# The order of the output projection's tiles, and where its four norms stand, in a fused decoder layer on eight cores

### What is the reference?

```
h = rms_norm(x, norm_mix)
proj = h @ w_in                       # q, k, v of MoBA; q, k, v, low rank, gate of GLA
o_a = moba_attention(...)             # 8 heads
o_g = rms_norm(gla_chunked(...), g_norm) * silu(rg)
x = x + concat([o_a, o_g]) @ w_out    # the output projection, and the residual
h = rms_norm(x, norm_xattn)
x = x + cross_attention(h, mem) @ w_xo
h = rms_norm(x, norm_mlp)
x = x + square(relu(h @ w_up)) @ w_down
out = rms_norm(x, norm_final)
```

### What was edited?

In the passes in which input projections follow (passes 1 to 7), the output projection goes through all four tiles with the first 512 columns of `w_out`, and then through all four tiles with the second 512. A tile's `norm1` stands behind its second half. Two of the four `norm2` stand inside the second half, the other two behind the second and the fourth `gp`. The output projection of the last group keeps its order. In TensorE's program the waits for the two inputs are made at the first `op` of each group, which is the same job as before.

```diff
+    def op_columns(ws, ci):
+
+        b = dict(s=ci // NG, g=ci % NG)
+        for c in range(2):
+            for t in range(TT):
+                P.add("op", bank=P.pool(), frees=("op.dve",), w=ws[c], t=t, c=c, **b)
+                if c:
+                    if t >= 2:
+                        norm2(1, HC, t - 2)
+                    norm1("op", b["s"], b["g"], t)
+
...
             ws = (P.slab("w_out", 0), P.slab("w_out", 512))
-            for _ in residual("op", ws, ci, 1):
-                pass
-            waits = [3]
+            if i < ngrp:
+                op_columns(ws, ci)
+                waits = [None, 2, None, 3]
+            else:
+                for _ in residual("op", ws, ci, 1):
+                    pass
+                waits = [3]
...
                 elif j.kind == "op":
                     for k in range(8):
-                        if j.t == 0 and j.c == 0:
+                        if j.n % 8 == 0:
```

### What does the profiler show before the change?

One profiled execution on the slowest core, in us unless ns is written; L12 is line 12 of the kernel. 1 busy time (PEld: TensorE's weight loads), 2 busy tenths in 40 slices (PEclk: granted clock), 3 DMA queues, 4 the chain that ended last, 5 costly groups with the idle time before them and its releaser, 6 DMA issues.

```text
span 2255.6 us, 36324 instructions; the slowest of 8 cores (2225.9 to 2255.6 us)
## 1 busy us (share of the span) xinstructions
PE 2073.2 (92%) x10702; PEld 994.9 (44%) x10912; DVE 1091.6 (48%) x2074; ACT 1046.8 (46%) x2233; POOL 148.0 (7%) x243
## 2 busy tenths in 40 slices
PE   5787899879999999999999998999999999999898
PEld 2343344434444444444444444444454444444443
DVE  4464255542655535455455535555355534445433
ACT  3442544326554375553543354444655536545412
POOL 2000001000000000000000000000000000000000
PEclk9999999989999999999999999999999999999999
DMA  9768979986577623335343532336233452334343
GB/s 185 121 106 141 177 129 179 180 232 170 133 184 191 204 75 122 117 125 189 110 156 133 210 114 101 128 133 218 76 122 131 158 176 73 129 113 141 112 151 131
DMA packets 100341, 325.65 MB, mean 144 GB/s; under 512 B 7400, under 2 KB 61048, under 8 KB 73792
## 3 DMA queue, kind: packets, MB, share of 16 engines
q0 software_dynamic: 80784, 239.43, 41.4%
q1 hardware_dynamic: 19376, 83.89, 10.4%
HBM read 330.70 MB, written 47.19 MB: 168 GB/s over the span
## 4 chain that ended last, share of the span: by engine, by line
PE 72%; DMA 9%; ACT 7%; DVE 6%; issue 6%; ACTq 0%; DVEq 0%; POOL 0%; SPq 0%; POOLq 0%
PE pbank L829 18%; PE pbank L821 16%; PE pbank L661 8%; PE pbank L699 4%; PE pbank L773 4%; PE pbank L781 4%; PE pbank L707 4%; PE pbank L813 4%; PE pbank L665 3%; DMA sb_wsl<-w_in 3%; PE pbank L655 1%; DMA sb_wsl<-wcopy 1%; DMA sb_wsl<-w_out 1%; ACT sb_xn L854 1%; DVE sb_hAC L1006 1%
## 5 line engine op out<-in xcount | busy, mean ns | idle before, releaser
L897 ACT ACTIVATE sb_PT<-pbank 128x512 bf16<-128x512 f32 (+3 forms) x640 | 327.2, 534 | 415.1 <-DVE pbank L1060 333.3
L821 PE MATMUL pbank<-sb_hAC,sb_wsl 128*128 128x512 bf16 (+2 forms) x2200 | 476.5, 362 | 14.0 <-DVE sb_hAC L1006 6.1
L829 PE MATMUL pbank<-sb_wsl,sb_big 128*128 128x512 bf16 x2000 | 471.4, 380 | 12.9 <-DVE sb_big L1146 5.6
L821 PEld LDWEIGHTS pbank<-sb_hAC,sb_wsl 128*128 128x128 bf16 x2240 | 209.6, 98 | 240.8 <-issue 23.4
L829 PEld LDWEIGHTS pbank<-sb_wsl,sb_big 128*128 128x128 bf16 x2048 | 197.8, 98 | 246.2 <-issue 21.7
L1133 DVE SCALAR_TENSOR_TENSOR sb_x<-pbank,sb_stat,sb_x 128x512 f32<-128x512 f32 x256 | 191.2, 749 | 163.0 <-PE pbank L829 159.9
L1146 DVE TENSOR_TENSOR sb_big<-sb_rtmp 128x512 bf16<-128x512 bf16 x256 | 108.7, 425 | 302.0 <-ACT sb_rtmp L957 301.5
L661 PE MATMUL pbank<-sb_hAC,sb_wsl 128*128 128x512 bf16 x999 | 232.4, 387 | 7.7 <-DMA sb_wsl<-w_in 3.1
L957 ACT ACTIVATE sb_rtmp<-pbank 128x512 bf16<-128x512 f32 x256 | 152.2, 597 | 176.5 <-PE pbank L821 170.2
L699 PE MATMUL pbank<-sb_QTx,sb_KTx 73*128 73x512 bf16 (+3 forms) x640 | 223.2, 351 | 10.2 <-ACT sb_glrT L883 7.3
L707 PE MATMUL pbank<-sb_PT,sb_VA 128*128 128x512 bf16 (+3 forms) x608 | 210.1, 348 | 0.8 <-ACT sb_PT L897 0.3
(11 more groups left out here) (138 smaller groups left out, 1983.0 us busy)
## 6 DMA issues: line engine op xcount, KB each, us to landing
sb_wsl<-wcopy POOLq DMA_DIRECT2D x176, 1024.0 KB, 5.4
wcopy<-sb_wsl SPq DMA_DIRECT2D x28, 1024.0 KB, 7.9
out<-sb_x SPq DMA_DIRECT2D x32, 512.0 KB, 5.4
sb_wsl<-w_in POOLq DMA_DIRECT2D x15, 1024.0 KB, 18.1
sb_xt<-x SPq DMA_DIRECT2D x29, 512.0 KB, 5.1
sb_x<-x SPq DMA_DIRECT2D x28, 512.0 KB, 10.9
sb_wsl<-w_up POOLq DMA_DIRECT2D x12, 1024.0 KB, 12.3
sb_wsl<-w_down POOLq DMA_DIRECT2D x12, 1024.0 KB, 15.2
```

What stands on the lines that cost most here:

```text
L821: i = e.matmul(bank[:, c0:c1], wk[:, k, cb * 128:(cb + 1) * 128], hAC[:, HC, k, c0:c1], start=k == 0, stop=k == 7)
L829: i = e.matmul(bank[:, :], big[:, k, tsl], wk[:, k, :], start=k == 0, stop=k == 7)
L897: e.activation(PT[:, j.n % 4, j.c:512], bank[:, j.c:512], AF.Exp).then_inc(S["ex.act"], 1)
```

### What were the times without the change?

| what | value |
|---|---|
| time, median of 3 runs | 2481.25 us (2261.4 to 2570.3) |
| the profiled execution's own time | 2257.16 us |
| span of its slowest core (core 2) | 2255.6 us |
| spans of the eight cores | 2225.9 to 2255.6 us |
| granted TensorE clock, by core | 0.979 to 0.986 |
| busy: PE, DVE, ACT | 2073.2 us (92%), 1091.6 us (48%), 1046.8 us (46%) |
| share of the chain that ended last: PE, DMA, ACT, DVE, issue | 72%, 9%, 7%, 6%, 6% |

### What did the forecast say?

TensorE bounds the kernel, standing still around the output projection mainly for weights. Slab waits give 18 us, norms cost 7: 11 us off 2261.4 us, about 2250 us, range 2230 to 2270.

### What happened to the run time?

The kernel now needs 1.0% less time.

| | before | after |
|---|---|---|
| time, median | 2371.95 us (4 runs, 2261.4 to 2570.3) | 2235.99 us (4 runs, 2232.07 to 2241.91) |
| ratio after / before | | 0.9899, 95% interval 0.9861 to 0.9936 |
| profiled execution's own time | 2257.16 us | 2237.44 us |
| span of its slowest core | 2255.6 us (core 2) | 2235.9 us (core 1) |
| granted TensorE clock, by core | 0.979 to 0.986 | 0.982 to 0.985 |

The ratio leaves out two of the runs before (2481.25 and 2570.3 us), which fell in a slower state that some executions fall in whatever the kernel; so the medians of the first line are not to be divided. The change makes the kernel about 1% faster: 0.0101 x 2261.4 = 22.8 us, with an interval of 14 to 31 us. Timed again, beside 23 runs of the kernel before (median 2254.49 us), the same change took 2231.08 us: ratio 0.9895, interval 0.9877 to 0.9913, or 23.7 us less.

A forecast was written before the change was run, and what follows sets the result against it.

The forecast's parts named there:

- the gain from the slabs: Output projection, second slab of w_out: shorter waits in passes 1 and 2 and vanished short waits give 5.2 + 5.2 + 7.9 = 18 us.
- each long wait: TensorE's waits for the second w_out slab in passes 1 and 2: each shrinks by 5.2 us, the rest stays.
- the short ones: Waits for slabs read from the copy, each under 5 us, 7.9 us together: all should vanish.
- the norms' price, 7 us: Norms' chain at the output projection: net loss of about 1 us in each of seven passes, 7 us.
- VectorE's order: A tile's second drain waits behind the previous tile's norm, about 4 us a tile, while TensorE ends a job every 1.75 us.
- The two transposes inside the second half: Norm transposes within the output projection's second half: about 2 us of waits expected.
- 0.81 us and a smaller one: Waits before the last transpose and an earlier one: both go, as that transpose moves behind the fourth projection.
- The way it could have ended slower: Late drains and gain multiplies also hold PSUM banks: over 4 us lost a pass, 2271 us; over 2% slower: 0.03.

### Why was the prediction right in the direction and wrong in the size?

The forecast was 2250 us, 11 us less than 2261.4; the change gave 22.8 us less (14 to 31), and 23.7 us (20 to 28) when it was timed again beside 23 runs of the kernel before. The time after, 2235.99 us, lies inside the range of 2230 to 2270 us, but the gain is twice the forecast one. Those 23.7 us are 12.7 us above the forecast's 11: the gain from the slabs was put 2.3 us too low (18 against 20.3 us), and the norms were priced at 7 us where their new order alone measured 1.4 us (from 2 us less to 4 us more); what is left of the 12.7 us lies within the intervals of the runs.

**Main cause of the outcome.** The output projection used its second slab of weights after one tile job of 1.75 us; the change puts four jobs ahead of it, which cuts TensorE's waits for slabs. With that alone, in the old order of tiles and norms (so that two of the four tiles read the other half of the weights, with the same number of matmuls), the kernel took 2232.4 us against 2254.49 us, ratio 0.991 (0.9886 to 0.9933): 20.3 of the full change's 23.7 us.

**The forecast's gain from the slabs, 18 us: near in size, and for the most part right in its reason.** It took each long wait to shrink by three jobs, 5.2 us, and the short ones to vanish. In the traces the mean wait of pass 1 went from 7.89 to 2.94 us and that of pass 2 from 12.43 to 7.60 us, and in passes 3 to 7 none is left. With the slabs alone, waits fell by 26.6 - 11.0 = 15.6 us over the eight cores; the forecast had taken core 2, the slowest one of the trace before, where they were 29.6 us. What it didn't see are two smaller gains; that 18 us came so near to 20.3 us is partly luck, since waits taken from the core with long ones stood in for gains that it left out.

The first: TensorE runs at half clock after such a wait (granted clock 0.50 in the 3 us behind that of 12.83 us); the five jobs behind it took 11.63 us after 12.83 us of idling and 11.13 us after 4.37 us, against 8.79 us after 0.58 us. Less waiting gave back 2.7 us there, averaged over the cores (the stretches from the first job of the output projection to the low-rank projection shrank by 142.4 - 124.1 = 18.3 us over the seven passes, of which waits are 15.6). The second: in pass 1 the stretch behind the output projection became 2.4 us shorter: on core 2 before, a wait of 3.12 us for a slab of `w_in` stood there (1.0 us in the mean of the eight cores), with slow matmuls behind it, and in the traces of the full change and of the slabs alone that wait is gone on every core. The change lets the slab ahead of it (`w_in` 2048) load some jobs earlier, since the first half of `w_out` is done with after four jobs.

Part of what pass 1 won was lost again further on in it: TensorE waited for slabs of `w_up` 4.4 and 3.6 us in two traces of the full change and 4.5 us with the slabs alone, against 2.9 us before (mean of eight cores). That it now reaches them sooner is the likely reason, and no run shows it.

**The step that failed: the norms' price, 7 us.** The forecast held that VectorE's order (a tile's drain waits behind the norm of the tile before, about 4 us a tile against 1.75 us of TensorE) would cost about 1 us in each of seven passes. With the new order of tiles, drains and norms alone, and the slabs alternating as before, the kernel was at 1.0006 of the time before (0.9992 to 1.0019), 1.4 us, and a loss of 7 us lies outside that. The mechanism is there, in VectorE's timeline of the full change in pass 4 (core 1):

```profile
1034.58 0.75 DVE L1018 TENSOR_SCALAR sb_xn<-sb_x,sb_stat 128x1024 bf16<-128x1024 f32 x1 [1.99 <-ACT sb_stat L873]
1035.25 0.68 DVE L1151 TENSOR_TENSOR sb_x<-pbank,sb_x 128x512 f32<-128x512 f32 x1
1037.92 0.75 DVE L1018 TENSOR_SCALAR sb_xn<-sb_x,sb_stat 128x1024 bf16<-128x1024 f32 x1 [1.99 <-ACT sb_stat L873]
1038.59 0.68 DVE L1151 TENSOR_TENSOR sb_x<-pbank,sb_x 128x512 f32<-128x512 f32 x1
1039.19 1.22 DVE L1021 TENSOR_TENSOR sb_hAC<-pbank,sb_vecs 128x1024 bf16<-128x1024 bf16 x1
```

VectorE waits 1.99 us for the factor of a tile, scales it in 0.75 us and only then drains the next tile. (The Trainium skill says the same of the queue: PSUM — Partial Sum Buffer, "Engine vs sequencer instructions", calls VectorE's queue strict FIFO. The order of the rows agrees.) From one scaling to the next it is 3.34 us, not 4. TensorE's timeline of the same stretch shows what reaches it:

```profile
1022.99 12.25 PE L788 MATMUL pbank<-sb_wsl,sb_mixT 128*128 128x512 bf16 x56
1035.48 0.61 PE L670 MATMUL pbank<-sb_ident_b,sb_xn 128*128 128x128 bf16 x8 [0.24 <-DVE sb_xn L1018]
1035.92 1.89 PE L788 MATMUL pbank<-sb_wsl,sb_mixT 128*128 128x512 bf16 x8
1038.82 0.61 PE L670 MATMUL pbank<-sb_ident_b,sb_xn 128*128 128x128 bf16 x8 [1.01 <-DVE sb_xn L1018]
```

The two transposes inside the second half wait 0.24 + 1.01 = 1.25 us, not 2. The forecast set against this the waits that go with the transposes moved back: 0.81 us and a smaller one, by the trace of before 1.1 us together. So the balance is a loss of some 0.1 us a pass and not of 1 us. Against the kernel with the slabs alone, whose transposes wait 0.60 + 0.81 = 1.41 us in pass 4, it is even a gain of that size. Over seven passes either is below what the runs resolve. The price was a small difference of two waits, taken seven times: 0.7 us too much for one of them became some 6 us in the sum.

**The way it could have ended slower**, late drains that hold PSUM banks: it didn't come about. In pass 3, from the first job of the output projection to the cross-attention, the kernel with the new use of the slabs and the old order takes 41.91 us, and the full change 41.79 us (mean of eight cores).

**The half clock as a cause in its own right** was shown by putting work into the waits: the kernel before, with 22.5 us of repeated matmuls in them (the first tile job done again while its successor waits for the slab), became 4.5 us faster (ratio 0.998, 0.9968 to 0.9992), and the granted clock by core went from the band of 0.979 to 0.986 to that of 0.985 to 0.989. About 4 us of that are seen in the stretches at the output projection, averaged over the cores.

**What stays open.** Between the cross-attention and the next output projection the full change's trace has 3.8 us more than that of before (1552.5 against 1548.7). The longer waits for `w_up` in pass 1 are 1.4 us of it; the rest wasn't pursued. A second trace of the full change has 1553.0 us, and the kernels with the slabs alone and with the norms alone have 1550.3 and 1550.7 us. The 2.4 us of pass 1 are put down to the slab of `w_in` by the traces alone, and no run separates what the shorter wait gave from what the clock behind it gave.

### What carries over to other kernels?

When an engine stops for a weight slab, count the jobs that can be done with the slab that is already there: ordering the tiles by slabs adds no work, and it moves both the need for the next one and the release of the last one. Look also at the loads that come after, since a wait that is removed can partly stand again before a later slab. Price a wait of TensorE at its length and the slow matmuls behind it. When a cost is the difference of two waits repeated in each pass, take both waits from rows of the trace and give the difference a range that includes zero, since it is multiplied by the passes.

### What did the runs show of the hardware that wasn't expected?

- A short wait can cost over half as much again: behind 2.91 us in pass 5 of the kernel before, 39 matmuls took 10.48 us, against 8.79 us behind 0.58 us in pass 3, 1.69 us more. Behind 1.59 us (pass 4 with the repeated job) they didn't slow: 40 in 8.79 us.
- After the wait of 12.83 us the granted clock was 0.50 in the first 3 us of TensorE's work, 0.54 from 3 to 6 us after TensorE's restart, and 1.00 from 6 to 9 us after it.
- Adding 22.5 us of matmuls to a kernel whose limit is TensorE made it 4.5 us faster, since they stood in its waits and the matmuls behind them ran at a higher clock.
